# Rounding the mixers' outputs on VectorE in two halves, output products in halves, one probability scaling moved to VectorE, and count arithmetic with scalar operands

### What is the reference?

```python
h = rms_norm(x, norm_g)
proj = h @ w_in                      # 15 groups of columns
# mixer A: an indexer scores all keys, the 256 best of each query are kept
score = einsum('bqh,bqhs->bqs', wi, relu(qi @ k_idx))
sel = top_k(score, 256)
o_a = softmax(q_a @ k_sel * scale + bias) @ v_sel
# mixer B: compressed, selected-block and sliding-window branches, gated
o_b = g0 * o_compressed + g1 * o_selected + g2 * o_window
y = concat([o_a * silu(z_a), o_b * silu(z_b)])
x = x + y @ w_out
...
```

### What does the change do?

One event of the list changes its engine, `pscale.7` to `dscale.7`: job 7, a window job of 768 keys. In the second selection step four operations on 128x1 values are written with a scalar operand instead of a tensor operand. ScalarE no longer rounds `y`; VectorE multiplies bank and gate into the rounded part directly, in two halves of two heads, and afterwards once more, whole, into the unrounded `y_full` from which the remainder is taken. The output products are split into the part that needs only the rounded `y` (`out_high`, in halves) and the one that needs the remainder (`out_low`); at the end of the kernel the first of these is issued for two chunks before any of the second.

```diff
-pv.3 low.pool.O1.0 select.2 t.6 qk.9 qk.10 pscale.7 pv.4 dscale.8 low.pool.O1.1 t.7 select.3 pv.5 t.8 low.pool.O1.2
+pv.3 low.pool.O1.0 select.2 t.6 qk.9 qk.10 dscale.7 pv.4 dscale.8 low.pool.O1.1 t.7 select.3 pv.5 t.8 low.pool.O1.2
...
-                elif what == "y":
-                    act.wait_ge(s_yf, y_done[what, n])
-                    nc.scalar.activation(yT[:, n, 0, :, :].bitcast(F32R), y_full, ACT.Copy).then_inc(s_yhi, 1)
...
-                    link(nc.vector.tensor_tensor(cnt2, kth, cnt2, ALU.subtract))
-                    link(nc.vector.tensor_tensor(cnt, cnt, kth, ALU.subtract))
+                    link(nc.vector.tensor_scalar(cnt2, kth, cnt2, None, ALU.subtract))
+                    link(nc.vector.tensor_scalar(cnt, cnt, kth, None, ALU.subtract))
                     link(nc.vector.tensor_scalar(cnt, cnt, 1.0, None, ALU.add))
-                    link(nc.vector.tensor_tensor(cnt2, cnt2, cnt, ALU.subtract))
+                    link(nc.vector.tensor_scalar(cnt2, cnt2, cnt, None, ALU.subtract))
                     link(nc.vector.tensor_scalar(cnt2, cnt2, ispos, None, ALU.mult))
-                    link(nc.vector.tensor_tensor(need, cnt2, cnt, ALU.add))
+                    link(nc.vector.tensor_scalar(need, cnt2, cnt, None, ALU.add))
...
                     dve.wait_ge(s_pv, last_pv[n])
+                    sums = sum_bank(n).rearrange("p (r h j) -> p h r j", r=NR, h=HG)
+                    gate_z, y_hi = (a.rearrange("p h (r j) -> p h r j", r=NR) for a in (zT[:, n, :, :], yT[:, n, 0, :, :]))
+                    for half in range(2):
+                        hs = slice(half * HG // 2, (half + 1) * HG // 2)
+                        nc.vector.tensor_tensor(y_hi[:, hs].bitcast(F32R), sums[:, hs], gate_z[:, hs], ALU.mult).then_inc(s_yhi, 1)
                     if done > 1:
-                        dve.wait_ge(s_yhi, done - 1)
                         dve.wait_ge(s_ylo, done - 1)
-                    nc.vector.tensor_tensor(y_full.rearrange("p h (r j) -> p h r j", r=NR),
-                                            sum_bank(n).rearrange("p (r h j) -> p h r j", r=NR, h=HG),
-                                            zT[:, n, :, :].rearrange("p h (r j) -> p h r j", r=NR), ALU.mult).then_inc(s_yf, 1)
+                    nc.vector.tensor_tensor(y_full.rearrange("p h (r j) -> p h r j", r=NR), sums, gate_z, ALU.mult).then_inc(s_yf, 1)
                 elif what == "y_low":
-                    dve.wait_ge(s_yhi, y_done["y", n])
+                    dve.wait_ge(s_yhi, 2 * y_done["y", n])
+                    dve.wait_ge(s_yf, y_done["y", n])
...
-            def out_products(n, m, dst):
+            def out_high(n, m, dst):
...
+                for half in range(2):
+                    pe.wait_ge(s_yhi, 2 * y_done["y", m] - 1 + half)
+                    for wp in (2, 1):
+                        for h in range(half * HG // 2, (half + 1) * HG // 2):
+                            mm(dst, yT[:, m, 0, h, :].bitcast(F32R), w_part(CH_O0 + n, wp)[:, m * HG + h, :].bitcast(F32R),
+                               start=(wp == 2 and h == 0), stop=False, skip_group_check=True)
+
+            def out_low(n, m, dst):
+
+                pe.wait_ge(s_ylo, y_done["y", m])
+                for h in range(HG):
+                    last = mm(dst, yT[:, m, 1, h, :].bitcast(F32R), w_part(CH_O0 + n, 2)[:, m * HG + h, :].bitcast(F32R),
+                              start=False, stop=(h == HG - 1), skip_group_check=True)
                 return last
...
             pe.wait_ge(s_lg, N_JOBS)
+            for n in range(2):
+                out_high(n, 0, ps[:, n, 0:CW])
             for n in range(N_OUT):
-                out_products(n, 0, ps[:, n, 0:CW]).then_inc(s_op, 1)
+                if n >= 2:
+                    out_high(n, 0, ps[:, n, 0:CW])
+                out_low(n, 0, ps[:, n, 0:CW]).then_inc(s_op, 1)
```

More of the change, by code:

```diff
@@ L1460, in _ @@
                     for c in range(BANK // CW):
-                        last = out_products(n * BANK // CW + c, 1, att_bank((what, n))[:, c * CW:(c + 1) * CW])
+                        dst = att_bank((what, n))[:, c * CW:(c + 1) * CW]
+                        out_high(n * BANK // CW + c, 1, dst)
+                        last = out_low(n * BANK // CW + c, 1, dst)
                     last.then_inc(s_opb, 1)
             pe.wait_ge(s_lg, N_JOBS)
+            for n in range(2):
+                out_high(n, 0, ps[:, n, 0:CW])
             for n in range(N_OUT):
-                out_products(n, 0, ps[:, n, 0:CW]).then_inc(s_op, 1)
+                if n >= 2:
+                    out_high(n, 0, ps[:, n, 0:CW])
+                out_low(n, 0, ps[:, n, 0:CW]).then_inc(s_op, 1)
 _SHARED = ["x", "rel_bias", "norm_g"]
```

### What does the profiler show before the change?

One profiled execution on the slowest core, in us unless ns is written; L12 is line 12 of the kernel. 1 busy time (PEld: TensorE's weight loads), 2 busy tenths in 40 slices (PEclk: granted clock), 3 DMA queues, 4 the chain that ended last, 5 costly groups with the idle time before them and its releaser, 6 DMA issues.

```text
span 272.6 us, 5088 instructions; the slowest of 8 cores (268.0 to 272.6 us)
## 1 busy us (share of the span) xinstructions
PE 250.9 (92%) x1796; PEld 219.5 (81%) x1796; DVE 197.2 (72%) x392; ACT 157.2 (58%) x489; POOL 143.2 (53%) x168
## 2 busy tenths in 40 slices
PE   7689999998999999997999999985986899999975
PEld 3389998986878998997989999975865777668965
DVE  0458859613779999968999999998797677772432
ACT  4446887364375379549898563868835574473210
POOL 1396274736998012836551684721669984764000
PEclk9999999999999999999999999996899999999999
DMA  7999007152003440270440917997000004100002
GB/s 177 293 343 326 31 1 245 36 201 75 1 2 135 160 170 1 65 245 0 157 155 5 295 21 144 216 266 272 0 4 0 0 2 173 59 2 0 4 0 77
DMA packets 16555, 29.70 MB, mean 109 GB/s; under 512 B 1169, under 2 KB 13329, under 8 KB 15506
## 3 DMA queue, kind: packets, MB, share of 16 engines
q1 hardware_dynamic: 16528, 29.38, 35.0%
q10 hardware_dynamic: 2, 0.00, 0.0%
HBM read 28.86 MB, written 0.52 MB: 108 GB/s over the span
## 4 chain that ended last, share of the span: by engine, by line
PE 50%; DVE 20%; POOL 9%; ACT 9%; DMA 6%; issue 4%; SPq 0%; POOLq 0%; ACTq 0%
PE ps L1279 13%; PE ps L1275 8%; DVE selmask L1054 8%; PE ps L1454 8%; PE ps L1427 5%; PE ps L1442 5%; PE ps L1398 4%; DMA w_raw<-in_w_narrow 3%; POOL w_low L701 3%; PE ps L1238 3%; DMA w_raw<-in_w_chunks 2%; PE ps L1319 2%; POOL ssq L669 2%; ACT nat L840 2%; ACT w_high L780 1%
## 5 line engine op out<-in xcount | busy, mean ns | idle before, releaser
L701 POOL TENSOR_TENSOR w_low<-w_raw,w_high 128x512 fp32r<-128x512 f32 (+1 forms) x36 | 50.3, 1398 | 13.0 <-DVE w_high L1005 9.1
L1279 PE MATMUL ps<-w_high,ht_parts 128*128 128x256 f32 (+1 forms) x384 | 52.7, 292 | 0.0
L1279 PEld LDWEIGHTS ps<-w_high,ht_parts 128*128 128x128 f32 x384 | 49.1, 200 | 0.1
L1054 DVE TENSOR_SCALAR_CACHE_REDUCE selmask<-score,topk_state 128x1024 bf16<-128x1024 f32 x33 | 44.0, 1333 | 0.9
L668 POOL TENSOR_SCALAR ssq<-ssq 128x1 f32<-128x1 f32 (+2 forms) x24 | 9.9, 412 | 43.1 <-ACT va L801 32.4
L767 ACT ACTIVATE junk<-ps 128x64 bf16<-128x64 f32 (+2 forms) x74 | 16.9, 247 | 24.2 <-PE ps L1279 23.5
L1279 PE MATMUL ps<-w_low,ht_parts 128*128 128x256 f32 (+1 forms) x192 | 27.4, 287 | 0.2 <-POOL w_low L701 0.2
L1279 PEld LDWEIGHTS ps<-w_low,ht_parts 128*128 128x128 f32 x192 | 25.1, 198 | 0.5 <-POOL w_low L701 0.5
L978 ACT ACTIVATE attention<-ps 128x512 f32<-128x512 f32 (+2 forms) x29 | 15.9, 564 | 13.8 <-PE ps L1442 13.7
L669 POOL TENSOR_TENSOR ssq<-ssq,minus_half 128x1 f32<-128x1 f32 (+2 forms) x24 | 20.6, 859 | 2.5
L1279 PE MATMUL ps<-w_high,hq_parts 128*128 128x256 f32 (+1 forms) x160 | 21.6, 288 | 0.0
(11 more groups left out here) (191 smaller groups left out, 566.5 us busy)
## 6 DMA issues: line engine op xcount, KB each, us to landing
w_raw<-in_w_chunks SPq DMA_DIRECT2D x16, 1024.0 KB, 7.2
x_in<-in_x SPq DMA_DIRECT2D x8, 512.0 KB, 13.0
attention<-in_lines SPq DMA_DIRECT2D x8, 256.0 KB, 7.5
w<-in_w_cmp SPq DMA_DIRECT2D x1, 1024.0 KB, 6.0
wo_raw<-in_w_chunks SPq DMA_DIRECT2D x1, 1024.0 KB, 7.0
w_raw<-in_w_narrow SPq DMA_DIRECT2D x1, 896.0 KB, 9.5
attention<-in_lines SPq DMA_DIRECT2D x4, 192.0 KB, 7.3
x_in<-in_xq SPq DMA_DIRECT2D x1, 512.0 KB, 10.2
```

The costliest lines, as they stand in the source:

```text
L701: nc.gpsimd.tensor_tensor(lo.bitcast(F32R), raw, hi, ALU.subtract).then_inc(s_wlo_pool, 1)
L1054: link(nc.vector.tensor_scalar(selmask[:, :], score, at, start, op, ALU.add, accum_out=into))
L1279: last = mm(bank[:, 0:w.shape[1]], h.bitcast(F32R), w, start=begin, stop=end)
```

### How long did it take before?

| What | Before |
|---|---|
| time, median of 3 runs | 272.3 us (271.86 to 272.45) |
| the profiled execution: its time, and its span | 274.37 us, 272.6 us |
| spans of the 8 cores | 268.0 to 272.6 us |
| TensorE busy | 250.9 us (92%) |
| VectorE, ScalarE, GpSimd busy | 197.2, 157.2, 143.2 us |
| chain that ended last: TensorE, VectorE, GpSimd, ScalarE | 50%, 20%, 9%, 9% |
| granted TensorE clock in 40 slices of 6.8 us | full (tenths 9) in all but two neighbouring slices near 190 us (6 and 8) |
| addition of one 128x256 piece of a bank to the residual on VectorE, L1212 | 0.42 us |
| output products of mixer A, L1398, 48 matmuls | 263.78 to 269.8 us |

### What happened to the run time?

The kernel now needs 1.0% less time.

The changed kernel took 270.07 us (median of 4 runs, 269.0 to 270.6) against 272.09 us (4 runs, 271.86 to 272.45). The two medians differ by 2.0 us. The ratio taken over the runs is 0.990, 95% interval 0.9869 to 0.9931: 1.0% faster, about 2.7 us. A second measurement on another chip gave 0.9874 (0.9843 to 0.9905), 3.5 us between the medians. The forecast was 4.15 us less; 270.07 us lies 0.2 us inside the upper end of the forecast's range. Executions in which the cores of one die ran at a clearly lower clock are left out of every time and ratio here.

What follows compares the result with a forecast made beforehand. TensorE's list, with holes where other engines hold it back, was taken to bound the attention stage. Gains of 3.5 + 0.95 = 4.45 us, less 0.3 us, took 272.3 to about 268.1 us, range 266.6 to 270.3 us.

Steps and rivals of the forecast that it cites:

- The end: From mixer A's product to the first output matmul: output matmuls start 0.95 us earlier, sixteen of them covering the remaining work.
- Mixer B's longer product: Mixer B's product on VectorE: an extra 0.8 us that falls where VectorE has slack.
- The hole closes: 2.5 us: Attention stage: VectorE scales job 7 in about 1.0 to 1.3 us, so TensorE's 2.54 us idle time for GpSimd disappears.
- waits that open: Deduction from the summed gains: 0.3 us for new waits as TensorE gets ahead.
- The counts: Attention stage, ahead of job 7: scalar operands save VectorE 2.2 us; TensorE recovers about 1.0 us of smaller waits.
- The way to the other side: Attention stage: one more low-clock slice, and VectorE giving back 2.5 us, lead to 273.2 us; chance of slower 0.03.
- A second slice of low clock: Denser attention stage keeps TensorE at its lower clock for one more slice, like that near 187 us: 2.7 us lost.

### Why was the prediction right in direction and too large?

**The main cause of the measured outcome.** The kernel became 1.0% faster (2.0 us between the medians, 2.7 us by the ratio; 3.5 us in a second measurement) by two gains, and 4.15 us were forecast. At the end, mixer A's product by halves starts the output matmuls 0.92 us earlier. In the attention stage TensorE's wait of 2.0 to 2.5 us for GpSimd's scaling of job 7 was exchanged for a wait of 1.2 to 1.4 us for VectorE behind the scan of the selection; with the cheaper counts ahead of it that is worth 2.1 us on the mean core (269.7 to 267.6 us with these two parts alone). The exchange, and not a plain closing, is why the gain is not 4 us. With GpSimd's weight splits moved from under the scan, the new wait shrank to 0.20 us or nothing and the mean core gained another 0.9 us.

**The end: right.** Said was: output matmuls 0.95 us earlier, the second half, the whole product and the remainder covered by sixteen matmuls. Measured: 7.94 us became 7.02 us on every core, in the change and with this part alone (ratio 0.9964). No matmul behind the first waited.

**Mixer B's longer product: right.** It costs nothing. From the reading of job 20's logits to mixer A's product every core took 39.76 us before and within 0.01 us of it after; TensorE runs there without a break, and what it had gained ahead was neither lost nor increased.

**"The hole closes: 2.5 us": the step that failed.** The hole closed, as forecast, but the forecast then let "most of it" reach the end and set aside 0.3 us for waits that open. The wait that opened was 1.2 to 1.4 us. With job 7's scaling alone moved to VectorE it was 1.43 to 1.45 us on all eight cores, and only 1.8 us reached even the fastest core. A wait of up to 1.4 us where 0.3 us were set aside is 1.1 us, and by as much the attention stage fell short: 3.5 less 0.3 us were forecast there, 2.1 us came on the mean core. The reason could be read before, on core 7 of the kernel before:

```profile
204.76 0.55 DVE L542 TENSOR_SCALAR attention<-attention,rsum,gateT 128x512 f32<-128x512 f32 x1
204.84 3.29 POOL L542 TENSOR_SCALAR soft_last<-soft_last,rsum,gateT 128x768 f32<-128x768 f32 x1 [2.41 <-DVE rsum L1175]
...
205.23 2.29 DVE L1097 TENSOR_TENSOR_SCAN causal<-selmask 128x1024 f32<-128x1024 bf16 x1
```

GpSimd's 3.29 us were 1.0 us of work (its other scalings of 768 keys took 0.98 us) and 2.3 us of waiting for the 2.29 us scan that ran inside them: the two engines exclude each other there. A scaling taken from GpSimd does not end the exclusion, it brings the next GpSimd instructions, the splits of the output weights, beside VectorE's. VectorE's scaling of job 8 and the scan behind it then took 4.00 us together on every core (1.31 and 2.69 us on five, 0.64 and 3.36 us on three), against 2.84 us before and 2.84 us again with the splits moved away. These 1.16 us stand ahead of the read of the next logits in VectorE's list, and they are nearly all of the new wait.

The Trainium skill says on its page "SBUF — State Buffer", section "Who interferes with whom": a VectorE instruction with two inputs in SBUF, or in a two-port mode, and a GpSimd instruction that reads SBUF hold a shared pair of ports exclusively for the whole instruction, and the one that comes second blocks. The changed kernel's traces agree: on one core the scan (3.36 us) ended 2.14 us after the GpSimd subtraction it had run into, and the cast behind it (2.49 us, otherwise 0.6 us) ended 0.41 us after the scan. The rows of the kernel before show that the order of two starts alone does not tell who waits: there GpSimd's scaling started 0.39 us ahead of the scan, and it was the scaling that waited. It had started while VectorE's scaling of job 8 ran, and VectorE went on to the scan without a pause; that this is why the turn did not pass to GpSimd is likely, but no run separates it.

**The counts, "2.2 us for VectorE, about 1.0 us recovered by TensorE": over-sized.** The form did what was said: 0.21 us each, with GpSimd busy. The 2.2 us were read from one core, and it was one of the worst three. The four old operations add up to 3.0 us on three cores, 2.5 us on two and 2.0 us on three, depending on which GpSimd instruction they met; the four new ones take 0.84 us on all. From job 6's logits to job 9's the cores took 8.7 to 10.3 us before and 8.5 to 8.6 us after: 1.7 us less on the core from which the forecast was read, 0.2 us less on three others, 0.9 us less in the mean. In the two other profiled kernels with the old operations (job 7's scaling alone moved, products by halves alone) no core took over 9.3 us, and the mean was 9.0 and 9.1 us, so the counts are worth 0.4 to 0.9 us there. At the end of the kernel they brought 0.4 us on the mean core when alone (ratio 0.9989, not told from 1), with the wait for GpSimd still 1.7 to 2.3 us long behind them, and 0.9 us on top of job 7's move (1.2 us without them, 2.1 us with them; measured on different chips, and the second known to 0.6 us only). Whether they need job 7's move to bring their full worth is therefore not shown.

The same section of the Trainium skill has VectorE instructions with at most one SBUF input, outside the two-port modes, free of that exclusion; the counts with scalar operands agree (0.21 us on every core).

**The way to the other side.** It had two halves, and both came in part. VectorE with job 7 ahead of the scan was to give back 2.5 us; it gave back 1.2 to 1.4 us, the wait above. (With its two prices the sum is 273.3 us, not 273.2.) A second slice of low clock was priced at 2.7 us. On the slowest core of the changed kernel the clock did fall, to 0.66 over 5 us, right behind the new wait (stretches as start and end, length, then busy times; the clock is the third number from the end):

```profile
203.00:208.00 5.00, 3.60 (x30) 2.97 (x26) 4.97 (x8) 1.89 (x7) 4.75 (x4) 1.00 0.00 0
208.00:213.00 5.00, 5.00 (x30) 4.03 (x30) 3.24 (x10) 2.98 (x8) 4.24 (x4) 0.66 0.00 0
```

From job 11's logits to job 16's this core took 9.27 us; the four others with the same 2.69 us scan took 6.9 us, so the fall cost it 2.3 us. It cost the time of this execution about 0.6 us, for without it core 4, at 268.2 us, would have been the slowest.

**The clock as a rival for the gain.** The old, longer hole brought the clock down more often. In the kernel before and the two kernels that kept the hole (counts alone, products by halves alone) the clock was below full right behind it on 15 of 24 cores; in the four profiled executions with the 1.2 to 1.45 us wait in its place on 2 of 32; with the splits moved away on none of 8. But the gain is not this. From job 9's logits to job 16's the kernel before took 14.7 us on its four cores at full clock and 15.4 us on its four others; the changed kernel took 13.2 us (scan 2.69 us) or 13.8 us (scan 3.36 us) at full clock and 15.5 us on core 2. At full clock alone 0.9 to 1.5 us were gained.

### What carries over to other kernels?

Before an instruction is moved from GpSimd to VectorE, ask how much of its duration is work and how much is a wait inside it for a VectorE instruction, and which GpSimd instruction will stand beside that one afterwards; here 3.29 us were 1.0 us of work. Where VectorE instructions that showed such waits (here a scan with two inputs and a scaling of 512 columns) have to run on the path, leave GpSimd's list empty under them: one reordering of weight splits gave 0.9 us on the mean core. And read a term from all cores, not from the slowest alone, since it is often the one on which that term is at its worst.

### What was not expected of the hardware?

- Operations on 128x1 values with two tensor operands, 0.16 us at best, took up to 1.29 us, because they waited for a GpSimd instruction to end; which of them paid differed from core to core.
- A gap of about 1.4 us in TensorE's work was followed on some cores by some microseconds near the lower clock level, and on others, with the same gap, by none. After a 1.41 us gap on core 2 the clock was 0.66 over 5 us; after a 1.37 us gap on core 7 of the same execution it stayed at 1.00. One such fall cost its core 0.7 us behind the old hole (15.4 instead of 14.7 us), 1.5 us in the last stretch (9.42 instead of 7.94 us) and 2.3 us behind the new wait (9.27 instead of 6.9 us). And since the time is that of the slowest of 8 cores, a fall can hide a gain: with job 7's scaling alone moved, the fastest core gained 1.8 us and the slowest 0.6 us, though how much of that difference is the clock was not isolated.
